# Expert weights cast at the turn of passes, a third x_tok tile, the combination on PE, and one transfer for an expert's three matrices

**Trace summary.** The page is one execution under the profiler, slowest core; times in us unless marked ns, Lnnn a source line. Parts: engine busy times, 40 slices in busy tenths (PEclk is TensorE's granted clock), DMA queues, the critical chain, the costliest instruction groups (busy, mean ns, idle before and its releaser), DMA issues.

```text
span 1919.1 us, 30263 instructions; the slowest of 8 cores (1895.0 to 1919.1 us)
## 1 busy us (share of the span) xinstructions
PE 1146.4 (60%) x10255; PEld 767.5 (40%) x10255; DVE 787.0 (41%) x1528; ACT 757.7 (39%) x1200; POOL 436.7 (23%) x545
## 2 busy tenths in 40 slices
PE   0676764846848577585450566666667666667800
PEld 0553542524525254262220444444445444444500
DVE  1454553634636355463232224232333333333467
ACT  0545352442524445253220234334444444444434
POOL 4211102121131210303001622122222222221065
PEclk9886886857859687695665788888888888888955
DMA  9533445849458475678991977777777777777475
GB/s 181 91 69 68 89 79 72 124 71 84 78 74 122 80 100 79 87 112 171 71 108 29 188 184 198 185 186 187 185 182 190 182 179 175 167 182 181 154 276 186
DMA packets 63636, 259.40 MB, mean 135 GB/s; under 512 B 13760, under 2 KB 14208, under 8 KB 44032
## 3 DMA queue, kind: packets, MB, share of 16 engines
q0 software_dynamic: 31024, 139.02, 48.1%
q1 hardware_dynamic: 32464, 118.46, 19.5%
HBM read 514.59 MB, written 92.03 MB: 316 GB/s over the span
## 4 chain that ended last, share of the span: by engine, by line
PE 32%; DMA 23%; issue 14%; ACT 14%; DVE 9%; POOL 4%; another core or an unknown queue 1%; ACTq 0%; DVEq 0%; SPq 0%; POOLq 0%
DMA xw<-w_exp,widx 15%; PE psum L788 8%; PE psum L1058 4%; ACT xw L1337 4%; PE psum L941 3%; PE psum L1040 3%; PE psum L1004 3%; DVE hT L1439 2%; DMA xt<-x_tok 2%; PE psum L1011 2%; DMA ab_s<-dtb 2%; ACT Yo L1332 2%; PE psum L1022 1%; DMA to_i<-Tv_scr,row_i 1%
## 5 line engine op out<-in xcount | busy, mean ns | idle before, releaser
L1337 ACT CAST xw<-xw 128x2048 bf16<-128x2048 f32 x90 | 170.9, 1899 | 217.4 <-DMA xw<-w_exp,widx 192.7
L788 PE MATMUL psum<-hT,win 128*128 128x256 bf16 x1792 | 253.1, 304 | 0.6 <-issue 0.6
L788 PEld LDWEIGHTS psum<-hT,win 128*128 128x128 bf16 x1792 | 185.6, 108 | 42.7 <-issue 2.7
L1711 DVE CAST xw<-xw 128x2048 bf16<-128x2048 f32 x90 | 109.7, 1219 | 194.4 <-DMA xw<-w_exp,widx 190.2
L674 POOL DMA_INDIRECT xb<-H_scr,tidx x64 | 86.0, 1344 | 195.4 <-PE psum L992 132.2
L1048 PE MATMUL psum<-ident_b,hm 128*128 128x128 bf16 x120 | 14.4, 257 | 185.0 <-ACT Yo L1332 184.9
L1420 DVE SCALAR_TENSOR_TENSOR acc<-raw,dcw_s,acc 128x256 f32<-128x256 f32 x288 | 117.6, 477 | 3.0 <-ACT acc L1191 2.8
L1022 PE MATMUL psum<-w,hmid 128*96 128x512 bf16 x512 | 115.8, 379 | 1.5 <-ACT xbT L1324 1.5
L1040 PE MATMUL psum<-xw,xoT 128*128 128x512 bf16 x480 | 108.5, 379 | 0.0
L1004 PE MATMUL psum<-xbT,w 128*128 128x192 bf16 x1024 | 100.6, 262 | 1.1 <-DVE xbT L1707 0.9
L1004 PEld LDWEIGHTS psum<-xbT,w 128*128 128x128 bf16 x1024 | 95.3, 106 | 14.1 <-issue 9.2
(11 more groups left out here) (328 smaller groups left out, 2282.3 us busy)
## 6 DMA issues: line engine op xcount, KB each, us to landing
Wb_scr<-w_exp POOLq DMA_DIRECT2D x48, 1024.0 KB, 12.1
w<-Wb_scr SPq DMA_DIRECT2D x48, 1024.0 KB, 10.4
w<-w_exp POOLq DMA_DIRECT2D x48, 1024.0 KB, 22.6
Ys_scr<-Yo SPq DMA_DIRECT2D x32, 384.0 KB, 3.2
acc<-x_blk SPq DMA_DIRECT2D x8, 1024.0 KB, 6.6
xt<-x_tok SPq DMA_DIRECT2D x16, 512.0 KB, 12.1
x_scr<-xt SPq DMA_DIRECT2D x16, 512.0 KB, 15.0
xw<-x_scr SPq DMA_DIRECT2D x16, 512.0 KB, 11.4
```

Source lines behind the costliest of these rows:

```text
L788: mm = e.matmul(ps(bk, TB, TB * j), lhsT=win[:, i0 + j, kc, :], rhs=hT[:, kc, :], start=(kc == 0), stop=(kc == 7))
L1337: e.copy(out=wov[:, 4096 * c + lo:4096 * c + hi], in_=stage[:, 4096 * c + lo:4096 * c + hi]).then_inc(s_cA, 1)
L1711: e.tensor_copy(out=wov[:, 4096 * c + lo:4096 * c + hi], in_=stage[:, 4096 * c + lo:4096 * c + hi]).then_inc(s_cV, 1)
```

**Old kernel.**

| | before |
|---|---|
| time, median of 3 runs | 1918.3 us (1916.97 to 1921.52) |
| profiled execution, its own time | 1920.67 us |
| span of its slowest core (core 6) | 1919.1 us |
| spans of the 8 cores | 1895.0 to 1919.1 us |
| PE, DVE, ACT, POOL busy | 60%, 41%, 39%, 23% |
| last step of the 32 passes, on core 6 | 1823.5 us |

**Reference program.**

```python
x = x + jnp.concatenate([y_a, y_b], axis=-1) @ w_out[l]
h = rms_norm(x, ffn_norm_g[l])
x = x + hier_moe(h, ...)      # top-1 of 4 groups, then top-2 of its 8 experts
return rms_norm(x, final_norm_g)

# hier_moe, for the rows of one expert e; each row's result is then
# scaled by its gate and added to its token
yb = (jax.nn.silu(xblk @ w_gate[e]) * (xblk @ w_up[e])) @ w_down[e]
```

**Patch.** Five things are changed. The casts of a further block's gate and up parts move to the end of their pass, and that of its down part to the start of the next pass, behind `sil` on ACT and `hmid` on DVE; POOL issues the transfer of block i-1 at the head of its loop, where it issued that of block i at the loop's end. `xt` has three tiles for two, and the next load into one is issued at steps L0 and RK. The three matrices of an expert come in one transfer with one semaphore for three. The load of expert 2's weights is issued behind the gather of `to_i`. In the combination PE multiplies the gathered rows by diagonal matrices of the gates (a high and a low bf16 part for each of the two gates, built by ACT), and DVE adds the sum to x1 and does the last scaling of all tiles.

```diff
 def casting_weights(e, m):
-    for c, dw in enumerate((d_wg, d_wu, d_wd)):
-        e.dma_start(out=wslot[s][:, 4096 * c:4096 * c + 4096]..., in_=w_exp[...]).then_inc(dw[s], 16)
+    e.dma_start(out=wslot[s][:].rearrange("p (a c) -> p a c", a=6), in_=w_exp[m * 128:(m + 1) * 128, :].rearrange("p (a c) -> p a c", a=6)).then_inc(d_wg[s], 16)
...
-            elif st == "D" and n == "RK" and b + 1 < NB:
-                for t in range(2):
+            elif st == "D" and n in ("L0", "RK"):
+                t = 0 if n == "L0" else 1
+                k = 2 * b + t
+                if k + 3 < NT:
...
-                    e.dma_start(out=xt[:, t, :], in_=x_tok[(2 * b + 2 + t) * 128:(2 * b + 3 + t) * 128, :]).then_inc(d_xt[t], 16)
+                    e.dma_start(out=xt[:, k % 3, :], in_=x_tok[(k + 3) * 128:(k + 4) * 128, :]).then_inc(d_xt[k % 3], 16)
...
         rows_in(1)
-        casting_weights(e, 2)
         e.wait_ge(s_Td, Td.at(0, "R3B"))
         for r in range(2):
             e.indirect_dma_start(out=to_i[:, 64 * r:64 * r + 64], ...)
+        casting_weights(e, 2)
...
         for i in range(NE):                      # POOL
+            if 1 <= i - 1 < NOV:
+                more_weights_in(i - 1)
             if i + 4 < NE:
                 rows_in(i + 4)
             if i + NSLOT in CAST_EXPERTS:
                 e.wait_ge(s_eP, EUSE[("D3", i)] + 1)
                 casting_weights(e, i + NSLOT)
             if i >= 1 and i + 1 < NOV:
                 more_rows_in(i + 1)
-            if 1 <= i < NOV:
-                more_weights_in(i)
...
+        for t in range(NT):                      # PE, combination
+            for dh in range(2):
+                for w, G in enumerate((G1, G2)):
+                    for lo in range(2):
+                        mm = e.matmul(ps(2 * (t % 4) + dh), lhsT=dg[:, t, w, lo, :], rhs=G[:, sl, dh * 512:(dh + 1) * 512], ...)
...
+            if i == NE - 1:                      # ACT, pass i
+                for t in range(8):
+                    diagonals(t)                 # 4 activations of 128x128
             e.activation(out=sil[:], ...)
             if o >= 0:
+                cast_part(o, 2, 0, 2048)
...
-            if 0 <= o + 1 < NOV:
-                cast_part(o + 1, 0, 0, 2048)
             result(i, 0)
-            if 0 <= o + 1 < NOV:
-                cast_part(o + 1, 0, 2048, 4096)
             result(i, 2)
...
             if 0 <= o + 1 < NOV:
-                cast_part(o + 1, 2, 0, 2048)
+                cast_part(o + 1, 0, 0, 2048)
+                cast_part(o + 1, 0, 2048, 4096)
...
-                e.scalar_tensor_tensor(out=x1[:, t, :], in0=G1[:, sl, :], scalar=gt1[:, t:t + 1], in1=x1[:, t, :], ...)   # DVE, end
-                e.scalar_tensor_tensor(out=x1[:, t, :], in0=G2[:, sl, :], scalar=gt2[:, t:t + 1], in1=x1[:, t, :], ...)
+                e.tensor_tensor(out=x1[:, t, :], in0=x1[:, t, :], in1=ps(2 * (t % 4), 1024), op=ALU.add)
```

More of the change, by code:

```diff
@@ L202, in build @@
     s_Da, s_Dd, s_Dg = sem("s_Da"), sem("s_Dd"), sem("s_Dg")
-    d_xt = [sem("d_xt0"), sem("d_xt1")]
+    d_xt = [sem("d_xt%d" % i) for i in range(3)]
     d_x1s = [sem("d_x1s0"), sem("d_x1s1")]
@@ L212, in build @@
     d_wg = [sem("d_wg%d" % i) for i in range(NSLOT)]
-    d_wu = [sem("d_wu%d" % i) for i in range(NSLOT)]
-    d_wd = [sem("d_wd%d" % i) for i in range(NSLOT)]
     h_wg = [sem("h_wg%d" % i) for i in range(NSLOT)]
-    h_wu = [sem("h_wu%d" % i) for i in range(NSLOT)]
-    h_wd = [sem("h_wd%d" % i) for i in range(NSLOT)]
     d_xo = [sem("d_xo%d" % i) for i in range(2)]
+    s_gb = sem("s_gb")
     d_st, s_cA, s_cV = sem("d_st"), sem("s_cA"), sem("s_cV")
@@ L227, in build @@
     d_g2 = [sem("d_g2_%d" % i) for i in range(NG)]
-    s_fz, s_cv, s_cva, s_cs, s_cn, s_cp, d_out = sem("s_fz"), sem("s_cv"), sem("s_cva"), sem("s_cs"), sem("s_cn"), sem("s_cp"), sem("d_out")
+    s_fz, s_cg, s_dg, s_cp, s_cv, s_cva, s_cn, d_out = sem("s_fz"), sem("s_cg"), sem("s_dg"), sem("s_cp"), sem("s_cv"), sem("s_cva"), sem("s_cn"), sem("d_out")
     SEM = {"Aa": (s_Aa, Aa), "Ad": (s_Ad, Ad), "Ca": (s_Ca, Ca), "Dd": (s_Dd, Dd)}
@@ L350, in build @@
     ro = sb(dense, "ro", [128, 2, 512], F32)
-    xt = sb(dense, "xt", [128, 2, D], F32)
+    xt = sb(dense, "xt", [128, 3, D], F32)
     xhi = sb(dense, "xhi", [128, 8, 128], BF16)
@@ L428, in build @@
     yidx = sb(ex, "yidx", [128, 2, NT], I32)
+    gt_b = sb(ex, "gt_b", [128, 2, NT], BF16)
+    gt_s = sb(ex, "gt_s", [128, 2, 2, NT], F32)
+    dg = wslot[2][:, 0:NT * 512].rearrange("p (t w l c) -> p t w l c", w=2, l=2, c=128)
     def plain_weights(e, m):
@@ L433, in plain_weights @@
         e.wait_ge(d_pre[m], 48)
-        for c, hw in enumerate((h_wg, h_wu, h_wd)):
-            e.dma_start(out=wslot[s][:, 4096 * c:4096 * c + 4096], in_=Wb[m * 128:(m + 1) * 128, 4096 * c:4096 * c + 4096]).then_inc(hw[s], 16)
+        e.dma_start(out=wslot[s][:], in_=Wb[m * 128:(m + 1) * 128, :]).then_inc(h_wg[s], 16)
     def casting_weights(e, m):
         s = m % NSLOT
-        for c, dw in enumerate((d_wg, d_wu, d_wd)):
-            e.dma_start(out=wslot[s][:, 4096 * c:4096 * c + 4096].rearrange("p (a c) -> p a c", a=2), in_=w_exp[m * 128:(m + 1) * 128, 4096 * c:4096 * c + 4096].rearrange("p (a c) -> p a c", a=2)).then_inc(dw[s], 16)
+        e.dma_start(out=wslot[s][:].rearrange("p (a c) -> p a c", a=6), in_=w_exp[m * 128:(m + 1) * 128, :].rearrange("p (a c) -> p a c", a=6)).then_inc(d_wg[s], 16)
     def sp_program(e):
@@ L455, in sp_program @@
         e.dma_start(out=ab_s[:, 1, :], in_=bass.AP(dtb_h, 0, [[0, 128], [1, 4]])).then_inc(d_small, 16)
-        for t in range(2):
+        for t in range(3):
             e.dma_start(out=xt[:, t, :], in_=x_tok[t * 128:(t + 1) * 128, :]).then_inc(d_xt[t], 16)
@@ L469, in sp_program @@
                     e.wait_ge(s_Dd, Dd.at(b, "X%d1" % t))
-                    e.dma_start(out=x1d[(2 * b + t) * 128:(2 * b + t + 1) * 128, :], in_=xt[:, t, :]).then_inc(d_x1s[t], 16)
+                    e.dma_start(out=x1d[(2 * b + t) * 128:(2 * b + t + 1) * 128, :], in_=xt[:, (2 * b + t) % 3, :]).then_inc(d_x1s[t], 16)
             elif st == "D" and n == "T01":
@@ L519, in sp_program @@
         for t in range(NT):
[L520 to L523, removed]
+            e.wait_ge(s_cn, t + 1)
             e.dma_start(out=out[t * 128:(t + 1) * 128, :], in_=x1[:, t, :]).then_inc(d_out, 16)
@@ L721, in pool_program @@
         e.wait_ge(s_Td, Td.at(0, "Y2"))
[L722 to L736, removed]
+        for t in range(NT):
+            sl = t % NG
+            if t >= NG:
+                e.wait_ge(s_cp, t - NG + 1)
+            e.indirect_dma_start(out=G1[:, sl, :], out_offset=None, in_=Ys, in_offset=bass.IndirectOffsetOnAxis(ap=yidx[:, 0, t:t + 1], axis=0)).then_inc(d_g1[sl], 16)
+            e.indirect_dma_start(out=G2[:, sl, :], out_offset=None, in_=Ys, in_offset=bass.IndirectOffsetOnAxis(ap=yidx[:, 1, t:t + 1], axis=0)).then_inc(d_g2[sl], 16)
     def pe_program(e):
@@ L946, in pe_program @@
                         kc = 4 * hh + q
-                        mm = e.transpose(ps(bk, 128, 128 * q), xt[:, t, kc * 128:(kc + 1) * 128], ident_f[:])
+                        mm = e.transpose(ps(bk, 128, 128 * q), xt[:, (2 * b + t) % 3, kc * 128:(kc + 1) * 128], ident_f[:])
                 elif n[0] == "L":
@@ L1005, in gate_up @@
             mm.then_inc(s_gate, 1)
-            e.wait_ge((h_wu if n in PRE_EXPERTS else d_wu)[s], 16 * LOADS[n])
             if n:
@@ L1016, in down @@
             e.wait_ge(s_hm, n + 1)
-            e.wait_ge((h_wd if n in PRE_EXPERTS else d_wd)[s], 16 * LOADS[n])
             for k in range(4):
@@ L1080, in pe_program @@
                 more_down(o)
+        for t in range(NT):
+            sl = t % NG
+            if t < 4:
+                e.wait_ge(s_eA, EDONE[EUSE[("D2", NE - 1)]][1])
+                e.wait_ge(s_eV, EDONE[-1][1])
+            else:
+                e.wait_ge(s_cv, t - 3)
+            e.wait_ge(s_dg, 4 * t + 4)
+            e.wait_ge(d_g1[sl], 16 * (t // NG + 1))
+            e.wait_ge(d_g2[sl], 16 * (t // NG + 1))
+            for dh in range(2):
+                k = 0
+                for w, G in enumerate((G1, G2)):
+                    for lo in range(2):
+                        mm = e.matmul(ps(2 * (t % 4) + dh), lhsT=dg[:, t, w, lo, :], rhs=G[:, sl, dh * 512:(dh + 1) * 512], start=(k == 0), stop=(k == 3))
+                        k += 1
+            mm.then_inc(s_cp, 1)
     RELEASE_B = {"bg": ("d", "X"), "e0": ("a", "E0"), "e1": ("a", "E1"), "kk": ("d", "N0"), "qk": ("d", "AT"), "nt": ("a", "B0"),
@@ L1288, in act_program @@
                         e.wait_ge(d_h2[t], 16 * b)
-                    e.activation(out=h2b[:, t, :], in_=xt[:, t, :], func=AF.Square, accum_out=ssd[:, t:t + 1]).then_inc(s_Da, 1)
+                    e.activation(out=h2b[:, t, :], in_=xt[:, (2 * b + t) % 3, :], func=AF.Square, accum_out=ssd[:, t:t + 1]).then_inc(s_Da, 1)
                 elif n in ("N0", "N1"):
```

(50 more changed lines are left out.)

**Forecast.** A further block's weight transfer was taken to pace the 32 passes, with the transfer engines bounding a pair near 37 us. 140 + 25 + 9 + 10 = 184 off 1918 gave 1734, with contention 1745 us; range 1690 to 1805.

**Effect.** The kernel now needs 3.8% less time.

The changed kernel took 1846.9 us, median of 4 runs (1840.7 to 1851.9), against 1919.9 us of the kernel before; the ratio is 0.9616 with a 95% interval of 0.958 to 0.9653. That is 73 us less, where 173 had been forecast. The profiled execution took 1840.7 us, its slowest core (core 3) spans 1839.0 us, the eight cores 1801.0 to 1839.0 us.

A forecast was written before the change was run, and what follows sets the result against it.

The forecast's parts named there:

- The casts at the turn of passes: Further blocks' passes: casts at the pass's end let PE do the down product and next gate and up while the transfer lands.
- The step that failed: Long passes: the awaited transfer lands as before, about 23 us after the pass began, stalling PE some 5 us, not 13.
- a floor of 37 us: Passes: transfer engines need 36 us of full use in a pair, so a pair can hardly fall below 37 us.
- the term of 10 us a pair: Pairs of passes with further blocks' weights: from about 49 us to 39 us, 10 less each.
- The 14 pairs: Passes in pairs of a long and a short one: 10 us less over 14 pairs, 140 us in all.
- that delay: Last pass: ACT's diagonals delay it; no size of its own was given.
- The wait for x_tok: Dense part: the 40.0 us wait should mostly go, but other streams stand close behind; 25 us counted.
- the 9 us for `to_f`: PE's wait of 9.2 us for to_f goes; 9 us counted.
- The end: Combination, 16 tiles in 81 us: PE at its low clock and ACT with its diagonals become the pace; 10 us gained.
- One transfer for three matrices: Expert weight loads: one transfer moves little, since they are issued three passes ahead.
- The rival in the prediction: Long passes: casts hold ACT, `sil` comes later, each loses 2 us more, about 1940 us; chance of slower 0.03.

**Why the direction was right and the size wrong.**

**The main cause.** The casts at the turn of passes did what was forecast, they let PE work on while a further block's transfer is awaited; but a pair of passes fell from 49.0 to 43.9 us only, since the transfers slow each other down when the passes push them together. In POOL's queue a further block's transfer stands behind the casting load of an even expert. That load took 26.2 us from issue to landing in the changed kernel. With the odd experts' loads cut to a twelfth and nothing else changed (these experts then compute with stale weights), it took 21.7 us, and a pair fell to 39.3 us, which is the forecast. The pages' rows of its issue (KB each, median us to landing) are those of the changed kernel, of that with the shortened loads, and of the kernel before with only the three matrices in one transfer, where pairs took 47.8 us:

```profile
w<-w_exp POOLq DMA_DIRECT2D x16, 3072.0 KB, 26.2
```

```profile
w<-w_exp POOLq DMA_DIRECT2D x16, 3072.0 KB, 21.7
```

```profile
w<-w_exp POOLq DMA_DIRECT2D x16, 3072.0 KB, 22.7
```

So the bytes of the odd experts' loads cost 4.6 us of a pair, nearly all that was missing. Moving the casts is enough to come to this pace: the kernel before with only that had pairs of 44.0 us. And the order of POOL's queue is not all that holds it: the changed kernel without 29 of the 30 further transfers, in which no cast waits any more, kept the ratio of 0.960 and took 648.9 us for passes 3 to 31 in place of 646.7, with the waits moved to result stores and weight loads. With both edits a pair fell to 36.3 us. So there are two limits, one close behind the other: one that goes with the bytes in flight, at 43 to 44 us with all of them, and the order of POOL's queue, at 39 us. Where the first one lies isn't shown. It can be the 16 engines, busy for 42.8 us of a 43.9-us pair, or the memory that all 8 cores share, or the order of SP's queue, in which the result stores stand behind the odd experts' loads: cutting these loads eases all three.

**The step that failed.** The prediction let the awaited transfer land when it had landed before, about 23 us after the pass began, so that PE would be held up for some 5 us in place of 13. It was held up for 131.0 us in 15 waits, 8.7 us each. The prediction bounded the pace by the share of busy time of the transfer engines, which it took for a reserve: 0.78 of a 30-us pass and 0.64 of a 19-us pass, "36 us of full use in a pair", so a floor of 37 us and an estimate of 39. But that busy time didn't stay what it was: for the same 8.9 MB a pair's packets kept the 16 engines busy for 37.1 us before and 42.8 after (means of the 8 cores), and those of POOL's queue, over the whole kernel, for 923 us before and 1010 after, with 139.02 MB in both. The step that failed is thus the term of 10 us a pair, which measured 5.1, and in it the overlap: the transfers were counted as if they took no longer side by side. The trace of the kernel before showed that a share below one is no reserve, in a stretch where the engines were already nearly full, at the start of the passes (last columns: DMA share, GB/s):

```profile
1060.00:1130.00 70.00, 38.44 (x313) 30.34 (x313) 14.09 (x20) 17.59 (x19) 30.49 (x21) 0.79 0.95 187
```

At a share of 0.95 it moved 187 GB/s, hardly more than the 183 GB/s of the passes at 0.74. The Trainium skill, in Perfetto Trace Analysis under Identifying the Most-Contended Engine, says that for transfers the share of busy time misleads, because there are 16 engines, and that their throughput against the memory's peak should be looked at instead. That the share misleads, these two rows bear out. They don't give the size, though: scaled by them a pair would have come to 49.0 x 183 / 187 = 48 us, about as far above 43.9 as 39 lies below, and a single 19-us pass of the kernel before moved 212 GB/s at a share of 0.64. What a stretch moves depends on which transfers it holds.

**The 14 pairs.** The term was 14 pairs at 10 us. Ten pairs gave 5.1 us each, and the ends gave back. The last five passes took 12.2 us more than before: the long passes fall differently, so that two of 28.5 and 25.8 us lie there in place of one of 31.6, and the last pass took about 24 us for 16, since ACT builds 32 diagonal matrices for 9.45 us ahead of its `sil`. The prediction named that delay and gave it no size.

**The smaller terms.** The wait for x_tok went as forecast, from 32.5 to 4.6 us in the mean of the cores, but the dense part ended only 9.7 us earlier, not 25: something else stood closer behind than counted, and which stream it was isn't shown. The first passes gained 16.8 us, not 9, and by another cause: the wait for `to_f` fell from 7.0 to 1.6 us, but the kernel before with only the casts moved, where that wait was 8.6 us, gained 17.8 us there. So the moved casts gave it, and the 9 us for `to_f` don't show. The end gained 19.7 us, not 10: PE was expected at its low clock, but in the last 79 us of the slowest core its granted clock was 0.82 in the mean, and most tiles' 8 matmuls took 1.89 us, the time that 8 such matmuls had at the higher level (2.4 GHz) in the passes, so PE paces nothing there; it waited 30.5 us for the gathers. One transfer for three matrices moved little, as forecast: alone it gave a ratio of 0.9958 (0.9907 to 1.0009), and undone in the changed kernel 0.959 in place of 0.9616. The four differences add up to 87 us in the mean of the cores (the median time, which goes by the slowest core, fell by 73), where 25 + 9 + 140 + 10 = 184 had been summed up.

**The rival in the prediction**, that ACT held by the casts would make each long pass 2 us longer, did not come: long passes went from about 31 to about 27 us.

**What to carry to other kernels.**

A share of busy time of the transfer engines below one isn't a reserve of the rest: transfers that are pushed together take longer each, here 42.8 us a pair for 37.1. To size a gain, ask how long the awaited transfer takes with the others beside it; one run with the others cut short tells their price, here 4.6 us a pair. When a wait for a transfer is taken off the path, look at what stands second: here the order of a queue would have allowed 39 us, and with all bytes in flight it was 44. A gain per period has to be counted without its ends, and what is put ahead of the last period, here 9.45 us of small activations, counts in full.

**What the runs showed of the hardware that was not expected.**

The same store of an expert's results landed ever later as the loads beside it came in larger packets and closer together. The pages' rows of its issue (KB each, median us to landing) are those of the kernel before, of that kernel with one transfer for an expert, of that kernel with the casts at the turn, and of the changed kernel:

```profile
Ys_scr<-Yo SPq DMA_DIRECT2D x32, 384.0 KB, 3.2
```

```profile
Ys_scr<-Yo SPq DMA_DIRECT2D x32, 384.0 KB, 6.8
```

```profile
Ys_scr<-Yo SPq DMA_DIRECT2D x32, 384.0 KB, 11.5
```

```profile
Ys_scr<-Yo SPq DMA_DIRECT2D x32, 384.0 KB, 18.3
```

From 3.2 us it went to 6.8 with packets of 24576 bytes for 8192 alone, to 11.5 with the casts at the turn alone, to 18.3 with both. The Trainium skill, in DMA: Bandwidth & Descriptors under Queues, rings and completion order, says that an engine takes turns between its queues packet by packet; a small packet then waits out a large one, which these rows bear out in kind. With three transfers put back in the changed kernel the store landed after 10.6 to 12.9 us on the seven cores whose traces show it, and the kernel took the same time within the noise (ratios of 0.959 and 0.9616), so there the later landing cost nothing that can be measured. It isn't free everywhere: without the further transfers, DVE waited for late stores, those of the further blocks' results, for 125.5 us in a stretch of 440. Whether smaller packets would help in that kernel wasn't tried.

An indirect transfer whose indices all lie beyond the bounds still has to come through its queue: ACT waited 155.7 us in all for those of the changed kernel. There the 30 of them add no bytes that the queue's table shows, and without 29 of them that table still has 139.00 MB; the page's line of memory reads, though, counts them in full, with the changed kernel first and that without them second:

```profile
HBM read 514.59 MB, written 92.03 MB: 330 GB/s over the span
```

```profile
HBM read 332.14 MB, written 92.03 MB: 228 GB/s over the span
```

The difference, 182.5 MB, is 29 times the 6.29 MB of one expert's f32 weights. As the queue's table has no such bytes, the reads of that line can't be taken as bytes that were moved.
